# Four weight matrices of a streamed decoder block, each laid out its own way in memory

### What is the reference?

```python
q, kv, nsa_g, z, xbc, dt, merge_g = split_columns(rmsnorm(x, attn_norm) @ w_in, IN_SIZES)
o_nsa = native_sparse_attention(q, kv, nsa_g, ...)
o_ssm = mamba2_mixer(z, xbc, dt, ...)
...
x = x + (sig(g_nsa) * (o_nsa @ w_branch_nsa) + sig(g_ssm) * (o_ssm @ w_branch_ssm)) @ w_out
x = x + peer_ffn(rmsnorm(x, ffn_norm), peer_w_q, peer_sub_keys, peer_u, peer_v)
```

### What was edited?

The host lays `mg1` out as four blocks for each piece (each a row of 2 KB per partition) and `bs` as two (4 KB). It puts 256 unused elements (1 KB) behind each 8 KB row of `wo`, and 1024 (4 KB) behind each of `wqa` and `wqb`. The load's patterns follow; what lands in the ring is the same.

```diff
 PIECE = 2048
+IN_BLOCKS = {"mg1": 4, "bs": 2}
+APART = {"wo": 256, "wqa": 1024, "wqb": 1024}
...
                 width = KT * SMALL if kind == "small" else PIECE
-                sp.dma_start(slot_ap(n, width), a[kind][i]).then_inc(landed[n % SLOTS], 16)
+                into, rows = slot_ap(n, width), a[kind][i]
+                if kind in IN_BLOCKS:
+                    into = into.rearrange("p (h c) -> p h c", h=IN_BLOCKS[kind])
+                    rows = rows.rearrange("h p c -> p h c")
+                elif kind in APART:
+                    rows = rows[:, 0:width]
+                sp.dma_start(into, rows).then_inc(landed[n % SLOTS], 16)
...
+    for n, blocks in IN_BLOCKS.items():
+        shared[n] = shared[n].reshape(-1, P, blocks, PIECE // blocks).transpose(0, 2, 1, 3)
+    for n, room in APART.items():
+        shared[n] = np.pad(shared[n], ((0, 0), (0, 0), (0, room)))
```

### What does the profiler show before the change?

One profiled execution on the slowest core, in us unless ns is written; L12 is line 12 of the kernel. 1 busy time (PEld: TensorE's weight loads), 2 busy tenths in 40 slices (PEclk: granted clock), 3 DMA queues, 4 the chain that ended last, 5 costly groups with the idle time before them and its releaser, 6 DMA issues.

```text
span 779.5 us, 11276 instructions; the slowest of 8 cores (775.9 to 779.5 us)
## 1 busy us (share of the span) xinstructions
PE 589.1 (76%) x4732; PEld 378.2 (49%) x4732; DVE 362.8 (47%) x645; ACT 254.0 (33%) x444; POOL 97.9 (13%) x84
## 2 busy tenths in 40 slices
PE   4799999998999999999888655666662565544355
PEld 3687878865668887877763200002221243221112
DVE  4835481535547564754441100001158788655641
ACT  4523231341425634322332000000212598644420
POOL 1200000000000000000000000000044377433230
PEclk9899999999999999999997765555666657655555
DMA  8999999999999999999999999999999999999994
GB/s 265 341 343 338 327 347 337 343 332 331 346 342 345 318 341 340 343 330 329 337 343 343 324 345 340 345 338 335 341 339 339 338 330 342 335 335 335 337 343 153
DMA packets 36689, 258.32 MB, mean 331 GB/s; under 512 B 4563, under 2 KB 4567, under 8 KB 5763
## 3 DMA queue, kind: packets, MB, share of 16 engines
q1 hardware_dynamic: 26784, 191.77, 72.7%
q0 software_dynamic: 9664, 65.30, 24.7%
q10 hardware_dynamic: 192, 0.55, 0.3%
HBM read 260.25 MB, written 0.26 MB: 334 GB/s over the span
## 4 chain that ended last, share of the span: by engine, by line
DMA 48%; PE 38%; DVE 7%; ACT 4%; issue 3%; POOL 1%; SPq 0%; DVEq 0%; POOLq 0%
PE bank L376 21%; DMA ring_sb<-peer_v,v_rows_sb 11%; PE bank L417 7%; DMA ring_sb<-w_wo 7%; DMA ring_sb<-w_v 6%; DMA ring_sb<-w_x 5%; DMA ring_sb<-w_wqb 4%; DMA ring_sb<-w_bn 3%; DMA ring_sb<-w_wqa 3%; DMA ring_sb<-w_bs 3%; PE bank L393 3%; DMA ring_sb<-w_wink 2%; DMA ring_sb<-peer_v,expert_sb 2%; DVE ring_sb L1660 2%; ACT w_hi_sb L903 1%
## 5 line engine op out<-in xcount | busy, mean ns | idle before, releaser
L1209 DVE TENSOR_TENSOR ring_lo_sb<-ring_sb,w_hi_sb 128x2048 fp32r<-128x2048 f32 x44 | 100.8, 2291 | 171.4 <-ACT w_hi_sb L903 171.1
L903 ACT ACTIVATE w_hi_sb<-ring_sb 128x2048 fp32r<-128x2048 f32 x44 | 84.1, 1912 | 195.1 <-DMA ring_sb<-w_x 83.2
L799 PE MATMUL bank<-ring_sb,g_row_sb 128*32 128x256 f32 x496 | 55.2, 590 | 91.1 <-DMA ring_sb<-peer_v,v_rows_sb 62.2
L417 PE MATMUL bank<-ring_sb,late_sb 128*32 128x512 f32 (+1 forms) x512 | 81.1, 759 | 48.8 <-DMA ring_sb<-w_bs 16.9
L376 PEld LDWEIGHTS bank<-h_hi_sb,w_hi_sb 128*128 128x128 f32 x576 | 71.2, 191 | 36.3 <-issue 31.4
L376 PE MATMUL bank<-h_hi_sb,w_hi_sb 128*128 128x256 f32 x576 | 78.4, 289 | 8.1 <-ACT w_hi_sb L903 7.4
L1660 DVE CUSTOM_DVE_ANT_0 ring_sb<-ring_sb,kT_sb 128x2048 f32<-128x2048 f32 x32 | 73.1, 2286 | 9.7 <-DMA ring_sb<-peer_u,expert_sb 9.5
L376 PE MATMUL bank<-h_lo_sb,w_hi_sb 128*128 128x256 f32 x576 | 75.1, 284 | 0.0
L376 PE MATMUL bank<-h_hi_sb,ring_lo_sb 128*128 128x256 f32 x576 | 75.0, 283 | 0.0
L799 PEld LDWEIGHTS bank<-ring_sb,g_row_sb 128*32 128x32 f32 x496 | 17.6, 149 | 114.0 <-DMA ring_sb<-peer_v,v_rows_sb 70.3
L376 PEld LDWEIGHTS bank<-h_lo_sb,w_hi_sb 128*128 128x128 f32 x576 | 71.8, 193 | 0.0
(11 more groups left out here) (285 smaller groups left out, 633.1 us busy)
## 6 DMA issues: line engine op xcount, KB each, us to landing
ring_sb<-w_mg SPq DMA_DIRECT2D x32, 1024.0 KB, 16.8
ring_sb<-w_q SPq DMA_DIRECT2D x16, 1024.0 KB, 13.6
ring_sb<-w_z SPq DMA_DIRECT2D x16, 1024.0 KB, 19.0
ring_sb<-w_x SPq DMA_DIRECT2D x16, 1024.0 KB, 17.0
ring_sb<-w_bn SPq DMA_DIRECT2D x16, 1024.0 KB, 22.2
ring_sb<-w_bs SPq DMA_DIRECT2D x16, 1024.0 KB, 26.3
ring_sb<-w_wo SPq DMA_DIRECT2D x16, 1024.0 KB, 26.0
ring_sb<-w_v SPq DMA_DIRECT2D x8, 1024.0 KB, 22.6
```

Source lines behind the costliest of these rows:

```text
L417: mm = pe.matmul(b[j * OWN:(j + 1) * OWN, 0:cols], lhs(kt), w[:, at:at + cols], start=(kt == 0), stop=(kt == KT - 1 and kind not in bias_r ...
L799: mm = pe.matmul(bank[h][j * OWN:(j + 1) * OWN, 0:S].rearrange("p (q c) -> p q c", q=2), pick_ap(e), by_block[:, h, j], start=False, stop= ...
L903: return act.activation(out, x, ACT.Copy)
L1209: v.tensor_tensor(lo_ap(n), slot_ap(n), hi_of(m).bitcast(F32), ALU.subtract).then_inc(lo_ready, 1)
```

### What were the times without the change?

| what | value |
|---|---|
| time, median of 3 | 780.37 us |
| profiled execution's own span, slowest core | 779.5 us |
| spans of the 8 cores | 775.9 to 779.5 us |
| TensorE busy | 589.1 us (76%) |
| VectorE busy | 362.8 us (47%) |
| ScalarE busy | 254.0 us (33%) |
| moved by DMA | 258.32 MB in 36689 packets, mean 331 GB/s |
| chain that ended last | DMA 48%, TensorE 38%, VectorE 7% |

### Faster or slower?

The kernel now needs 0.64% more time.

The changed kernel takes 784.54 us (median of 18 runs, 783.08 to 808.58), the kernel before, run beside it, 781.75 us. The ratio is 1.0064, 95% interval 1.0042 to 1.0085: slower by 5.0 us (3.3 to 6.6). The profiled execution spans 781.5 us (777.5 to 781.5 us over the cores) against 779.5 us. Medians take in every run, while the ratio leaves out the most disturbed ones but still counts three of the changed kernel (790.87, 792.51 and 793.84 us) in which two cores had a granted clock of only 0.77 to 0.79, so it may overstate the loss.

The account below looks back on a forecast made before the run. Weight loads bound the kernel, with DMA engines at 1.00. Small packets add between nothing and 9.2 + 3.1 = 12.3 us, taken as 5 us, rows further apart zero: 785.5 us, range 778.5 to 795.

Parts of the forecast that it names:

- main cause: Loads of mg1: each row cut into four 2 KB packets, up to 9.2 us for 16 pieces, the larger upper-bound part.
- A full DMA share passes the loss on: Where mg1 arrives: TensorE busy all 95 us, but DMA engines at 1.00 too, so extra cost per megabyte is paid whole.
- upper term: Loads of mg1 and bs: 115 ns per 2 KB packet, from the key table, makes 9.2 + 3.1 = 12.3 us more.
- term for `bs`: Loads of bs in two packets per row: 190 ns more a piece, 3.1 us for 16 pieces.
- discount: Total for mg1 and bs: somewhat less than half of the 12.3 us was taken, 5 us.
- lower term: From the output's 2 KB packets, at most 87 ns each, less than 97: packets can hide their cost, nothing added.
- rows set further apart: Loads of wo, wqa and wqb: packets stay 8 KB, only further apart in memory; effect put at zero.
- strongest way to the other side: Loads of wo, wqa, wqb: spread reads reach 360 GB/s, 93 us not 99, small packets free: 774 us; chance of faster 0.12.

### Why the prediction came out in size but not in all its parts

**The main cause, as forecast.** The kernel became slower by 0.64% (0.42 to 0.85), 5.0 us by the ratio and 2.8 us by the medians, and 785.5 us, a loss of 5 us, had been predicted for the measured 784.54 us. The main cause is the cutting of the rows of `mg1` into packets of 2 KB. With `mg1` alone cut so the kernel lost 3.3 us (ratio 1.0042, 1.0026 to 1.0058). A 2 KB packet took 103.4 ns of a DMA engine where a quarter of an 8 KB packet is 96.5 ns, some 28 ns more for a row and 3.5 us for the matrix. With seven matrices cut so, 112 pieces in place of 16, the loss was 22.9 us, 0.20 us for each piece against 0.21.

**A full DMA share passes the loss on, as forecast.** The prediction held that busy TensorE would not shield `mg1`, as the DMA engines are never idle and later stages wait for them. The engines' share in the stretch of `mg1` is 1.00 before and after. In the trace after, the first piece behind `mg1` was issued 4.1 us later and the last weight piece of all 3.7 us later.

**It is the number of packets, not their places.** With the four 2 KB packets of a row near each other the rate from 290 to 350 us was 321.5 GB/s, with four distant blocks 320.5 GB/s, with whole rows 334.9 GB/s. Nor is it that SyncE is held while it issues: with `bs` in two blocks alone it was held 2.7 us in the median at each piece, and the kernel took the same time (1.0002, 0.9992 to 1.0012), with the engines still at 1.00.

The Trainium skill, DMA: Bandwidth & Descriptors, section "Why small descriptors are slow (HBM only)", names a fixed overhead of about 3 cycles for each packet inside the engine. The runs agree that there is a cost per packet. At the fabric's 850 MHz (same page, section "Specifications") three cycles are 3.5 ns, an estimate by that page; the measured difference was 28 ns for the three packets more in a row, 9 ns each, and the measurement decides.

**The upper term was mis-sized.** The prediction took 115 ns for a 2 KB packet from 32 packets of the key table, a small load early in the kernel, so 9.2 us for `mg1` and 3.1 us for `bs`, and then kept less than half of the sum, 5 us, without a reason for that share. Thousands of packets gave 103.4 ns, hence 3.5 us. With `bs` alone in rows of 4 KB the kernel took 0.1 us more, at most 0.95 us; in the trace the rate where they arrive was 2% lower (330.9 GB/s against 337.7), 1.0 us in 50. So the term for `bs` was too high as well, by a factor of three or so. The sample was too small: the same 48 packets took 3.2% of their 8 us before and 2.8% after, though nothing about them was changed, and the second reading would have given 99 ns. The discount, not the term, brought the sum near. The lower term, 87 ns for the output's packets, by which small packets might cost nothing, was no price of a load either: they are stores at the very end, with no other traffic on the core.

**The rows set further apart had been put at zero: this step missed.** With them alone the kernel was 2.7 us faster (ratio 0.9966, 0.9954 to 0.9978). The forecast's strongest way to the other side named such a gain, at 6 us with small packets free; it is smaller, and the small packets aren't free. What makes it isn't shown: the stretch of these matrices holds 0.4 us of it in the one execution traced, and the padding also moves what lies behind them in memory. Nor is the gain shown beside the blocked matrices. On a further chip the whole change and the same without the rows set apart took 784.7 and 785.3 us in the median of the cores.

**What stays open.** The parts on one chip sum to +0.6 us (+3.3, 0, -2.7); the whole cost 2.8 to 5.0 us at first and +4.4 us on a further chip. There the blocked matrices without the rows set apart cost 8.6 us (5.3 to 12.0) by the slowest core, but only 4.8 us by the median core, and the rate in the stretch of `mg1` was no lower than with `mg1` alone cut. So the 3.5 us of small packets are shown; the rest of the account isn't closed, and that the predicted total came so near owes something to chance.

### What carries over to other kernels?

Where the DMA engines are busy all the time, price a layout by packets, in whichever stage it lies: here rows of 2 KB cost about 7% more engine time than rows of 8 KB, rows of 4 KB lowered the rate by 2% but cost the kernel at most 0.95 us for 16 MB, and a TensorE that looks busy doesn't hide it. Take a packet's price from a stretch with thousands of them, not from a few among other traffic. A change that alters only the distance of rows should be timed, not put at zero. And where single cores run late, compare the median core too: by the slowest core a part here seemed to cost 8.6 us, by the median core 4.8.

### What did the runs show of the hardware?

- SyncE's issue of a 1 MB load took 0.33 us in the median while pieces had 8 packets of data for each engine. With more it was held: 2.7 us in the median for `bs` in rows of 4 KB, and in the kernel with seven matrices in rows of 2 KB, 3.3 us for `bs`, as the row below shows. As a rough estimate from these rows, loads landed in the median 23.8 and 17.7 us after their issue began; less the time held, and at 3.1 and 3.3 us for each megabyte, 6.7 and 4.4 pieces were under way, or some 115 and 145 packets for each engine. So a queue seems to take about that many before the issuer waits. With `bs` alone held so the kernel took the same time (1.0002, 0.9992 to 1.0012).

```profile
L352 SPq DMA_DIRECT2D ring_sb<-w_bs x16: 1072/3322/9315, 432.7 to 488.8; - x16
```

- The kernel before took 781.75, 792.58 and 785.59 us beside the three sets of kernels. These differences, 4 to 11 us, are as large as the whole effect or larger, so only ratios on one chip say anything.
